# Sums of squares over the partitions in four column tiles, added by one more product

### What does this kernel compute?

```python
def rms_norm(x, gain):
    xf = x.astype(jnp.float32)
    y = xf * lax.rsqrt(jnp.mean(xf * xf, axis=-1, keepdims=True) + EPS)
    return (y * gain.astype(jnp.float32)).astype(x.dtype)

x = x + rms_norm(mixer(rms_norm(x, mix_pre)), mix_post)
x = x + rms_norm(conv_ffn(rms_norm(x, ffn_pre)), ffn_post)
```

### Which lines change?

The sums at the turns are made per four chunks: four products with 32 columns of ones each write four different groups of 32 partitions of the same bank, each group summing two of the eight chunks. ScalarE then copies the bank to `rstd_in`, and one product with the full matrix of ones adds the 128 rows. Each partial sum thereby counts 32 times, which the scale of the logarithm takes back. The squares get four buffers of half a row in the place of two.

```diff
-        def act_rstd(act, dst, b, lo, n):
-            return nc.scalar.activation(dst[:, lo:lo + n], PB[:, 4 + b, 0:n], ACT.Ln, bias=epsc, scale=1.0 / D_MODEL)
+        def act_rstd(act, dst, b, lo, n, copies=1):
+            return nc.scalar.activation(dst[:, lo:lo + n], PB[:, 4 + b, 0:n], ACT.Ln, bias=epsc, scale=1.0 / (copies * D_MODEL))
+
+        def sq_part(b, c):
+            return sq[:, c // 2 % 2, PART[c % 2]]
...
-            if c >= 2:
-                act.wait_ge(sq_summed, at + c - 1)
-            nc.scalar.activation(sq[:, c % 2, PART[b]], hT[:, c, PART[b]], ACT.Square).then_inc(sq_ready, 1)
+            if c % 4 == 0:
+                act.wait_ge(sq_summed, at + c)
+            nc.scalar.activation(sq_part(b, c), hT[:, c, PART[b]], ACT.Square).then_inc(sq_ready, 1)
+
+        def act_quarters(act, norm, b):
+
+            act.wait_ge(sq_summed, squares[norm] + KD * (b + 1))
+            nc.scalar.activation(rstd_in[:, PART[b]], PB[:, 4 + b, 0:HALF], ACT.Copy).then_inc(quarter_out, 1)
+
+        def act_pre_factor(act, norm, b):
+
+            act.wait_ge(quarter_summed, 2 * TURNED.index(norm) + b + 1)
+            act_factor(act, rstd_in, b, 32)
...
             for c in range(KD):
                 act_pre(act, then, post, 1, c)
-                if c == 1:
-                    act.wait_ge(sq_summed, squares[norm] + KD)
-                    act_factor(act, rstd_in, 0)
-            act.wait_ge(sq_summed, squares[norm] + 2 * KD)
-            act_factor(act, rstd_in, 1)
+                if c == 0:
+                    act_quarters(act, norm, 0)
+                if c == 2:
+                    act_pre_factor(act, norm, 0)
+            act_quarters(act, norm, 1)
+            act_pre_factor(act, norm, 1)
...
             def stats(b, c):
-                if c == 0:
+
+                if c == 3:
                     pe.wait_ge(rstd_ready, stat[post] - 1 + b)
                 pe.wait_ge(sq_ready, squares[norm] + KD * b + c + 1)
-                nc.tensor.matmul(PB[:, 4 + b, 0:HALF], ones, sq[:, c % 2, PART[b]], start=c == 0,
-                                 stop=c == KD - 1).then_inc(sq_summed, 1)
+                for g in range(4):
+                    last = nc.tensor.matmul(PB[32 * g:32 * g + 32, 4 + b, 0:HALF], ones[:, 0:32], sq_part(b, c - 3 + g),
+                                            start=c == 3, stop=c == KD - 1)
+                last.then_inc(sq_summed, 4)
+
+            def quarters(b):
+
+                pe.wait_ge(quarter_out, 2 * TURNED.index(norm) + b + 1)
+                nc.tensor.matmul(PB[:, 4 + b, 0:HALF], ones, rstd_in[:, PART[b]], start=True,
+                                 stop=True).then_inc(quarter_summed, 1)
...
             for b, lag in enumerate((3, 4)):
                 for c in range(KD + lag):
+                    if c in (3, 7):
+                        stats(b, c)
                     if c < KD:
-                        stats(b, c)
                         chunk(b, 0, c)
+                    if b and c == 1:
+                        quarters(0)
                     if b == 0 and c == 2:
                         pe_post(pe, post, 1)
                     if c >= lag:
                         chunk(b, 1, c - lag)
+                    if b and c == KD + lag - 3:
+                        quarters(1)
```

More of the change, by code:

```diff
@@ L259, in build @@
         hid = sem("hid")
+        quarter_out, quarter_summed = sem("quarter_out"), sem("quarter_summed")
+        TURNED = ["ffn_pre0", "kv", "ffn_pre1"]
         ba_done, ba_out = sem("ba_done"), sem("ba_out")
@@ L499, in act_scaled, with act_factor @@
             return last
-        def act_factor(act, dst, b):
-            last = act_rstd(act, dst, b, b * HALF, HALF)
+        def act_factor(act, dst, b, copies=1):
+            last = act_rstd(act, dst, b, b * HALF, HALF, copies)
             last.then_inc(ac.sem, ac.inc())
```

### Where does the old version spend its time?

How to read it: one execution, slowest core, us unless ns; L and a number is a source line. 1 busy time by engine, 2 the same in 40 slices (tenths; PEclk the granted TensorE clock), 3 DMA queues, 4 the chain that set the end, 5 groups by cost and what they waited for, 6 DMA issues and landing times. The chain is left out here.

```text
span 1844.9 us, 36986 instructions
## 1 busy us (share of the span) xinstructions
PE 1730.1 (94%) x14094; PEld 1607.7 (87%) x14094; DVE 1013.3 (55%) x1850; ACT 712.2 (39%) x1239; POOL 388.7 (21%) x581
## 2 busy tenths in 40 slices
PE   8999888879799999999999999799899999999997
PEld 6999677768598999999998998465598999999997
DVE  4672455560527676767225433567537767668224
ACT  4332333321546333336225312455536333336222
POOL 1553344432001222221000000343300222221000
PEclk9999999987899999999999999899999999999999
DMA  5222211100522222222222224899721222222222
GB/s 172 70 90 80 72 36 36 36 21 1 194 80 69 80 80 80 87 83 97 91 91 69 80 69 183 271 312 321 246 82 58 80 80 80 88 82 80 89 91 86
DMA packets 78377, 188.68 MB, mean 102 GB/s; under 512 B 9442, under 2 KB 25186, under 8 KB 77906
## 3 DMA queue, kind: packets, MB, share of 16 engines
q1 hardware_dynamic: 71618, 168.38, 27.3%
q0 software_dynamic: 6672, 19.10, 3.1%
HBM read 175.90 MB, written 11.55 MB: 102 GB/s over the span
## 5 line engine op out<-in xcount | busy, mean ns | idle before, releaser
L702 PE MATMUL PB<-parts,wparts 128*128 128x288 f32 x8664 | 1169.2, 297 | 21.6 <-DVE wparts L671 10.5
L702 PEld LDWEIGHTS PB<-parts,wparts 128*128 128x128 f32 x8664 | 1163.4, 190 | 26.0 <-DVE wparts L671 20.8
L661 ACT ACTIVATE wparts<-ring 128x1024 fp32r<-128x1024 f32 x198 | 209.9, 1060 | 682.7 <-PE PB L702 681.9
L671 DVE TENSOR_TENSOR wparts<-ring,wparts 128x1024 fp32r<-128x1024 f32 x174 | 212.9, 1225 | 272.3 <-ACT wparts L661 262.8
L1061 POOL COPY cnew<-arena 128x2 f32 (+1 forms) x106 | 115.0, 1085 | 343.9 <-DVE arena L986 341.1
L998 DVE SCALAR_TENSOR_TENSOR arena<-arena,ffw 128x512 f32<-128x512 f32 x176 | 133.8, 760 | 19.3 <-DVE arena L999 12.5
L983 DVE TENSOR_TENSOR arena<-PB,stats 128x288 f32<-128x288 f32 x88 | 40.3, 458 | 127.9 <-PE PB L702 121.3
L712 PE MATMUL PB<-parts,wparts 128*128 128x288 f32 x648 | 104.7, 310 | 3.9 <-DVE parts L541 3.3
L712 PEld LDWEIGHTS PB<-parts,wparts 128*128 128x128 f32 x648 | 90.9, 188 | 12.9 <-DVE parts L541 7.3
L1256 PE MATMUL PB<-arena 64*64 64x64 f32 x1500 | 61.3, 234 | 18.2 <-DVE arena L1483 14.6
L1256 PEld LDWEIGHTS PB<-arena 64*64 64x64 f32 x1500 | 56.6, 148 | 22.9 <-issue 9.7
(11 more groups left out here) (303 smaller groups left out, 1957.8 us busy)
## 6 DMA issues: line engine op xcount, KB each, us to landing
ring<-in_w SPq DMA_DIRECT2D x198, 512.0 KB, 3.4
arena<-in_kpages SPq DMA_DIRECT2D x64, 256.0 KB, 5.8
arena<-in_vpages SPq DMA_DIRECT2D x64, 256.0 KB, 5.4
arena<-in_kpages POOLq DMA_DIRECT2D x64, 128.0 KB, 2.7
arena<-in_vpages POOLq DMA_DIRECT2D x64, 128.0 KB, 4.9
membuf<-in_w SPq DMA_DIRECT2D x8, 512.0 KB, 5.7
arena<-in_state_dn SPq DMA_DIRECT2D x6, 512.0 KB, 5.2
o_dns_s<-arena SPq DMA_DIRECT2D x6, 512.0 KB, 3.9
```

The costliest lines, as they stand in the source:

```text
L661: nc.scalar.activation(wparts[:, 0, k, :], ring[:, k, :], ACT.Copy).then_inc(hi_ready, 1)
L671: nc.vector.tensor_tensor(wparts[:, 1, k, :], ring[:, k, :], wparts[:, 0, k, :].bitcast(F32), ALU.subtract).then_inc(lo_ready, 1)
L702: last = nc.tensor.matmul(dst(b), wparts[:, part, k, block * P:(block + 1) * P], x[:, row_, b * HALF:(b + 1) * HALF], start=start and part ...
```

### What were the times without the change?

| What | Value |
|---|---|
| Time, median of 3 | 1850.42 us (1849.77 to 1853.62) |
| Span of the profiled execution | 1844.9 us |
| TensorE matmul busy | 1730.1 us, 94% |
| TensorE weight load busy | 1607.7 us |
| VectorE busy | 1013.3 us, 55% |
| ScalarE busy | 712.2 us, 39% |
| Records of the stats product, line 757 | 96, 406 ns each (median) |
| ScalarE's waits for that product, line 423 | 6.3 us, 3 times |

### What was predicted before the run?

At the three turns VectorE's chunks and a slackless chain from last sum to TensorE's restart were taken as the bound, not TensorE. Three delays of 1.2 us make 3.6, with switching 4, giving 1854.4 us, range 1851 to 1859.

### Did it help?

New time over old: 1.0046, so close to no change.

The changed kernel takes 1858.79 us (median of 4 runs, 1851.61 to 1862.69), the kernel before 1850.10 us (median of 4, 1849.62 to 1853.62). The ratio is 1.0046, 95% interval 1.0028 to 1.0063: slower by 8.7 us.

The account below looks back on a forecast made before the run.

Parts of the forecast that it names:

- TensorE is not the bound in the turns: Second half of each turn: VectorE hands over chunks one by one; TensorE's 4.3 us saved become waiting for them.
- hardly later: Up0 turn: products needing the seventh chunk, ready at 573.22 us, were said to come almost at once.
- A group of four tiles at about 0.6 us: Sums at the turns: four overlapping tiles estimated at 0.48 us plus something for the switch of tiling.
- a sum, 0.48 us: TensorE in the turns: one stats product priced as 1.28 us stretch less 0.80 for six chunk products.
- The chain behind the last sum has no slack: End of turn: last sum, logarithm, exponential, weights' high and low parts, TensorE's next product; any delay passes on whole.
- The last group at about 574.0: Up0 turn: last tile group stands before the eighth chunk, bound by VectorE and two chunks of products; ends near 574.7.
- 1.2 us a turn: End of turn: adding product starts near 576.4, 1.2 us later than the last sum now; TensorE restarts that much later.
- The adding product 2.4 us behind the last group: Up0 turn: copy of about 0.4 us beside four chunk steps of 0.40 each puts the adding product near 576.4.
- Only the three turns: Whole kernel: the delay counted at the three turns alone, three times 1.2 or 3.6 us, with some switching 4.
- The strongest way to the other side: Turns: if TensorE's order sets the whole second half, 3.2 us less a turn, time 1841 us; faster given 0.08.
- 4.0 us in place of 7.2: Second half, TensorE's order: sums and steps before the adding product, 4.0 us, against fifteen sums before, 7.2 us.

Follow-up runs that it names:

- first profile: Profiled execution of the changed kernel's first measurement, no further edit: quickest of its four runs, 1851.61 us.
- third profile: Profile of the changed kernel run once more without any edit: 1862.11 us (one run).

### Why was the prediction right in direction and range, and too small?

The forecast was 4 us more, and 8.7 were measured. That the time lies in the stated range, 1851 to 1859 us, is in part luck: it does so by 0.2 us, and the same kernel run again took 1860.90 (median of four), 1862.11 and 1860.96 us.

**TensorE is not the bound in the turns: right in the main.** The prediction said that what TensorE saves on the sums becomes waiting for VectorE. TensorE's busy time fell from 1730.1 to 1723.3 us, and its chunk products' waits for VectorE's chunks rose from 10.6 to 19.4 us. But towards the end of a turn TensorE had been behind: the seventh chunk was ready at 573.22 us and its products began at 574.16, not "hardly later". With the tiles and without the adding step the last group started 0.9 us earlier in the turn than the last sum had.

**A group of four tiles at about 0.6 us: somewhat too little.** From the start of a group to the next full product it is 0.62 us (574.88 to 575.50). But the prediction priced a sum, 0.48 us, by the stretch of one sum and six chunk products, 1.28 us. In the kernel with the adding product moved ahead, a group and the six chunk products between it and the adding product take 1.53 us (574.68 to 576.21), so by that count a group costs 0.73 us: four products in 1.5 times the time of one. The Trainium skill, "TensorEngine Tiling (Array Packing)", Key Properties, says that tiles run weight loads and products in parallel and that a change of the tiling mode drains the engine; the trace agrees with the first, as the eight records of a group, 0.41 us each (median), take 0.69 us together. Its weight loads stop 0.17 us ahead of the group and 0.47 us behind it.

**The chain behind the last sum has no slack: right.** The product that completes the sum came 2.29 us later in the turn, and TensorE's restart 2.28 us later.

**The last group at about 574.0, "the bound of VectorE and two chunks of products": here it failed.** This is the step that made 1.2 us a turn out of what measured 2.3. It took VectorE's chunks as fixed. But the change also makes ScalarE wait in the middle of the second half, for the first half's adding product, which stands in TensorE's order behind a chunk product that waits for VectorE. ScalarE idles 0.76 us there, does its logarithm and exponential, and only then writes the high part that VectorE needs; VectorE stands still 0.77 us, and the seventh chunk is ready 0.86 us later. From that chunk to the group it is 1.04 us, where the prediction counted two chunks of products, 0.80. The last group so starts only 0.05 us earlier in the turn than the last sum did, in place of the 1.2 us that the prediction counted on. With the first half's logarithm and exponential moved behind the chunks, and nothing else, VectorE's stop was gone and the turns into up0 and up1 took 32.46 and 32.45 us in place of 33.30 and 33.32. It was the wait and not the work of the two instructions: with the adding step left out and both still in mid-half, no chunk was late.

**The adding product 2.4 us behind the last group: right.** It was 2.34. That the place in TensorE's order makes most of it was shown by moving the product ahead of two chunk steps as well: 1.53 us, and turns of 31.65 and 31.66 us in place of 32.46 and 32.45.

**Only the three turns: nearly.** In the middle turn TensorE's granted clock fell from 1.00 to 0.50 for 3.4 us in the first profile of the changed kernel, and that turn is 3.6 us longer and not 2.3; in two of its four profiles there is no such fall and the turn is 2.3 us longer. In that first profile the first 3.4 us of the up0 stage were also granted half the clock: 14 products started there in place of 25. The prediction had neither. The longer wait ahead of that stage (3.90 us in place of 2.31) does not by itself explain the fall: at the start of up1 the clock fell behind 2.31 us in the kernel before too, at the start of up0 it fell behind 2.13 us with the tiles and no adding step, and with both waits shortened it did not fall there behind 3.10 us. What decides it stays open.

**The main cause of the measured 8.7 us** is the adding step and its two waits: they make the three turns 6.9 to 8.2 us longer in every profile of the changed kernel (98.16 to 99.45 us in place of 91.27). Without the copy and the adding product, and with the tiles kept (its norm factors are then not the reference's), the turns took 90.00 us together and the kernel 1842.98 us; in runs on the same chip the kernel before took 1848.65 us and the whole change 1860.90. With the adding step kept and both waits shortened the kernel took 1849.04 us, the time of the kernel before within the interval. The times differ by more than the turns (17.9 us against 8.2 between the tiles without the adding step and the whole change); the rate of the long stages' products, 133 or 130 ns each, which fell out differently from run to run, lies in that difference, and how much of it is chance stays open. A profile of the changed kernel with the same rate in both up stages as the profile before has a span 15.4 us longer: 8.2 are the turns, 4.4 the up0 and down0 stages, where the kernel before kept the full clock at the start of up0 and ran down0 at the higher rate, and the rest lies elsewhere.

The strongest way to the other side that the prediction named, TensorE's order setting the whole second half, does not happen even with the adding taken away: that kernel gains 0.8 us in the turns into up0 and up1, and not 3.2. The prediction's sum for it, 4.0 us in place of 7.2, also left out the first half's adding product; with its 0.48 us the gain would have been 2.7 us a turn and the time 1842 us.

### What carries over to other kernels?

Tiles that run side by side make a sum cheap, but the step that adds their parts is a round trip through two engines' queues; before TensorE's saving is counted, follow that round trip to whoever waits for the factor. Where an instruction is put into an in-order queue, ask what stands ahead of the one that it waits for: a wait for TensorE in the middle of ScalarE's chunks can hold the very chunks that TensorE waits for. Give such a wait to a place where the engine idles anyway, and place the product right where its operand lands.

### What did the runs show of the hardware that was not expected?

The same products run at one of two rates for a whole stage at the full granted clock. In 200 us of an up stage either 1502 or 1541 of them start (133.2 or 129.8 ns each by that count), and in every trace an up stage keeps one of the two rates from its beginning on. In the kernel without the adding both up stages ran at the higher one:

```profile
640.00:840.00 200.00, 200.00 (x1541) 200.00 (x1540) 1.00 0.25 84
1460.00:1660.00 200.00, 200.00 (x1541) 200.00 (x1540) 1.00 0.25 84
```

For the 2016 products of an up stage that follow the turn (42 units of 48) the two differ by 7 us. The down stage has it too: in 70 us of down0 541 products started in the profile before the change, and 527 in two of the changed kernel. The same instructions of one kernel ran at either rate, so it is no matter of their order; what sets it was not found. Runs of one kernel differ by 10 us, and between the changed kernel's first and third profile 7.8 of 10.5 us lie in the stages behind the up1 turn, where the rate differs; so a change worth 2 us a turn is read from the turns in the trace and not from a few times.

The fall of the clock in the middle turn of the changed kernel, in the view of windows (each engine's busy time and instructions: PE, weight loads, VectorE, ScalarE, GpSimd; then the granted clock):

```profile
997.00:1002.50 5.50, 3.69 (x24) 2.98 (x22) 4.78 (x11) 4.00 (x9) 0.00 (x0) 1.00 0.16 34
1002.50:1005.90 3.40, 3.20 (x11) 2.10 (x15) 2.82 (x7) 1.61 (x4) 0.00 (x0) 0.50 0.40 114
```

The same stretch of the kernel before, which kept its clock:

```profile
992.00:997.50 5.50, 4.96 (x31) 3.91 (x29) 4.78 (x11) 3.89 (x9) 0.00 (x0) 1.00 0.13 34
997.50:1000.90 3.40, 2.54 (x12) 1.54 (x11) 2.82 (x6) 2.95 (x7) 0.00 (x0) 1.00 0.37 116
```

The sums that were taken out had filled TensorE's waits there: it was busy 3.69 of 5.5 us in place of 4.96, and then fell from 2.4 to 1.2 GHz. That it fell for this reason is not shown: in two other profiles of the same kernel TensorE was busy 3.67 and 3.68 us of the same stretch, and the clock stayed at 1.00. With the tiles and no adding step it fell there too. The two halves' logarithms of the output norm lie 10.75 us apart with the fall and 9.37 without, so it cost 1.4 us of that turn. With the tiles alone they lie 10.64 us apart; by that the middle turn of 29.59 us would have taken 28.3 without the fall, 0.9 less than before the change (an estimate).
